# Whole-row norms block by block behind the projection ahead, an earlier unit matrix, and the last store in halves

**Trace summary.** The page is one execution under the profiler, slowest core; times in us unless marked ns, Lnnn a source line. Parts: engine busy times, 40 slices in busy tenths (PEclk is TensorE's granted clock), DMA queues, the critical chain, the costliest instruction groups (busy, mean ns, idle before and its releaser), DMA issues. The chain is left out here.

```text
span 3624.6 us, 47366 instructions
## 1 busy us (share of the span) xinstructions
PE 3411.2 (94%) x19255; PEld 3017.9 (83%) x19255; DVE 2607.2 (72%) x4526; ACT 1400.1 (39%) x1883; POOL 827.5 (23%) x534
## 2 busy tenths in 40 slices
PE   7999998999999999999999899789989899999998
PEld 6968678899999998788887786779989898888886
DVE  3356544268868796788887497449898797788887
ACT  4324542232322475333333445333332575333333
POOL 0000000003333231243332000002444331233332
PEclk9999999999999999999999899889999999999999
DMA  4212123259989899899997120217888799999996
GB/s 130 80 36 70 47 93 106 82 175 325 319 275 337 279 342 336 329 349 361 360 364 279 53 70 6 99 64 237 295 300 280 260 353 333 339 362 362 358 360 236
DMA packets 373517, 855.62 MB, mean 236 GB/s; under 512 B 22513, under 2 KB 237345, under 8 KB 340146
## 3 DMA queue, kind: packets, MB, share of 16 engines
q1 hardware_dynamic: 299570, 584.12, 46.1%
q0 software_dynamic: 73728, 268.47, 20.5%
HBM read 746.58 MB, written 105.93 MB: 235 GB/s over the span
## 5 line engine op out<-in xcount | busy, mean ns | idle before, releaser
L292 PE MATMUL ps<-ht_hi,parts 128*128 128x384 f32 (+1 forms) x5008 | 1383.9, 353 | 53.9 <-DVE parts L275 49.6
L292 PEld LDWEIGHTS ps<-ht_hi,parts 128*128 128x128 f32 x5008 | 933.2, 192 | 101.0 <-DVE parts L275 55.6
L275 DVE TENSOR_TENSOR parts<-ring,parts 128x2048 fp32r<-128x2048 f32 (+1 forms) x317 | 724.1, 2285 | 387.1 <-ACT parts L267 386.8
L267 ACT ACTIVATE parts<-ring 128x2048 fp32r<-128x2048 f32 (+1 forms) x317 | 606.3, 1913 | 842.8 <-PE ps L1375 676.1
L292 PE MATMUL ps<-ht_lo,parts 128*128 128x384 f32 (+1 forms) x2504 | 875.7, 350 | 0.0
L1735 POOL DMA_INDIRECT scr<-in_p_rows_u,cst x256 | 432.4, 1689 | 975.5 <-DVE scr L1613 644.3
L320 ACT ACTIVATE scr<-ps 128x384 f32<-128x384 f32 (+2 forms) x497 | 244.2, 504 | 1024.6 <-PE ps L292 971.2
L1735 POOL DMA_INDIRECT scr<-in_peer_v,cst x256 | 375.4, 1466 | 765.9 <-DVE xres L1630 618.6
L1375 PE MATMUL ps<-parts,ht_lo 128*128 128x512 f32 x2304 | 529.0, 390 | 6.5 <-DVE ht_lo L1699 6.5
L1375 PE MATMUL ps<-parts,ht_hi 128*128 128x512 f32 x2304 | 529.3, 391 | 4.5 <-DVE ht_hi L1699 4.5
L1375 PEld LDWEIGHTS ps<-parts,ht_lo 128*128 128x128 f32 x2304 | 433.8, 188 | 96.8 <-DVE ht_lo L1699 6.9
(11 more groups left out here) (236 smaller groups left out, 2504.6 us busy)
## 6 DMA issues: line engine op xcount, KB each, us to landing
ring<-in_peer_u SPq DMA_DIRECT2D x128, 1024.0 KB, 8.1
ring<-in_peer_v SPq DMA_DIRECT2D x128, 1024.0 KB, 7.7
hbuf<-scr SPq DMA_DIRECT2D x128, 384.0 KB, 7.7
gbuf<-scr SPq DMA_DIRECT2D x96, 512.0 KB, 8.5
scr<-gbuf SPq DMA_DIRECT2D x64, 768.0 KB, 9.6
scr<-hbuf SPq DMA_DIRECT2D x64, 768.0 KB, 12.0
ring<-in_w_in SPq DMA_DIRECT2D x35, 1024.0 KB, 5.3
scr<-in_w_ada SPq DMA_DIRECT2D x48, 512.0 KB, 9.5
```

The lines of the kernel that those rows point to most:

```text
L267: e.activation(halves(m)[0], slot_view(m)[:, 0:units[m][0]], ACT.Copy).then_inc(A.sem, A.up(("hi", m)))
L275: e.tensor_tensor(lo, slot_view(m)[:, 0:units[m][0]], hi.bitcast(F32), ALU.subtract).then_inc(V.sem, V.up(("lo", m), ("slot", m)))
L292: ins = e.matmul(ps, l, r, start=(i == 0), stop=(i == n - 1))
```

**Timings so far.**

| what | value |
|---|---|
| median of three runs | 3629.63 us |
| the profiled execution, its own time | 3626.34 us |
| its span in the profile | 3624.6 us |
| TensorE matmuls busy | 3411.2 us (94%) |
| VectorE busy | 2607.2 us (72%) |
| ScalarE busy | 1400.1 us (39%) |
| mean bandwidth of the DMA engines | 236 GB/s |

**Computes.**

```python
def first_block(x, ...):
    h = rmsnorm(x, norm_mix_g[l])                    # norm 1 of whole rows
    proj = h @ w_in[l]
    ...                                              # gated linear attention, window attention
    x = x + merged @ w_out[l]
    x = x + peer_layer(rmsnorm(x, norm_ffn_g[l]), w_peer_q[l], ...)      # norm 2
    return x

def second_block(x, ...):
    h = rms_norm(x, g_mix[l]) * (1.0 + scale1) + shift1                  # norm 3
    proj = h @ w_in[l]
    ...                                              # sparse attention, forgetting attention
    x = x + gate1 * (mixed @ w_out[l])
    h2 = rms_norm(x, g_ffn[l]) * (1.0 + scale2) + shift2                 # norm 4
    x = x + gate2 * peer_ffn(h2, w_peer_q[l], ...)
    return rms_norm(x, g_final)                      # last norm

def rms_norm(x, g):
    return x * lax.rsqrt(jnp.mean(x * x, axis=-1, keepdims=True) + EPS) * g
```

**Patch.** Each norm gets a root of its own for each block, with waits of its own. The two norms ahead of the layers of experts run their first blocks in between the last quarter (s = 3) of the projection ahead; the third norm runs between the last additions to x, and its projection takes each block as soon as that block is split. Projections with tokens as columns can start on the first 256 tokens. In the first norm, x of block 0, the gain and the unit matrix are sent first, and the rest of the constants behind the first weight unit. The last norm scales and stores each block when it is ready; the last block in two halves of 512 columns, with two of GpSimd's additions now on VectorE.

```diff
+        def cols_by_half(e, w, wv, keys, tag, *names):
+            banks = [bank(w, key) for key in keys]
+            for t in range(2):
+                tk = slice(256 * t, 256 * t + 256)
+                w.wait_ge(*at_point("ht", tag, 2 * t + 1))
+                for i, key in enumerate(keys):
...
+                    matmuls(e, banks[i][:, tk], [x for cc in range(NC) for x in three(
+                        wv[0][:, cc, cols], wv[1][:, cc, cols], HTh[:, cc, tk], HTl[:, cc, tk])], *done)
...
-            def act_root(self, e, w):
-                for b in range(NB):
-                    for name in self.rows[b]:
-                        w.wait_ge(*at_point(*name))
...
-                root_act(e, w, self.tag, self.ss)
...
+            def squares(self, e, w, b):
...
+            def root(self, e, w, b):
+                w.wait_ge(*at_point("mean", self.tag, b))
+                e.activation(self.ss[:, b:b + 1], self.ss[:, b:b + 1], ACT.Sqrt).then_inc(A.sem, A.up(("root", self.tag, b)))
...
+            def row(self, e, w, b):
+                ss = self.ss[:, b:b + 1]
+                w.wait_ge(*at_point("root", self.tag, b))
+                e.reciprocal(ss, ss).then_inc(V.sem, V.up())
...
+                ins = e.scalar_tensor_tensor(out=h, in0=X[:, b, :], scalar=ss, in1=self.gain, op0=ALU.mult, op1=ALU.mult)
...
+            def act_behind(self, e, w):
+                for b in range(NB):
+                    self.squares(e, w, b)
+                    self.root(e, w, b)
+                    if b >= 2:
+                        self.high(e, w, b - 2)
+                for b in (2, 3):
+                    self.high(e, w, b)
+
+            def dve_behind(self, e, w, put):
+                put(0)
+                put(1)
+                self.mean(e, w, 0)
+                self.row(e, w, 0)
+                put(2)
+                self.mean(e, w, 1)
+                self.row(e, w, 1)
+                self.mean(e, w, 2)
+                self.row(e, w, 2)
+                put(3)
+                self.low(e, w, 0)
+                self.mean(e, w, 3)
+                self.row(e, w, 3)
+                for b in (1, 2, 3):
+                    self.low(e, w, b)
...
@@ join_pe, and in the same way mixed_pe with norm_p2
                 for blk in range(NB):
                     rows_major(e, w, ("wo", s, blk), v, 256, blk, *([("used", m)] if blk == NB - 1 else []))
+                    if s == 3 and blk >= 2:
+                        norm_p1.turn(e, w, blk - 2)
+            norm_p1.turn(e, w, 2)
+            norm_p1.turn(e, w, 3)
@@ join_dve, and in the same way mixed_dve with norm_p2
+            norm_p1.dve_behind(e, w, lambda blk: joined(e, w, 3, blk))
@@ Peer.pe
-                self.norm.pe(e, w)
-                w.wait_ge(*at_point("ht", self.norm.tag))
...
+                    if s == 0:
+                        cols_by_half(e, w, v, [(tag, "qp", 0), (tag, "qp", 1)], self.norm.tag, ("used", m))
@@ the third norm
+        def norm2_dve(e, w):
+            norm_2.mean(e, w, 0)
+            norm_2.row(e, w, 0)
+            for b in (2, 3, 4, 5):
+                peer1.added(e, w, b)
+            norm_2.mean(e, w, 1)
+            norm_2.row(e, w, 1)
+            for b in (6, 7):
+                peer1.added(e, w, b)
+            norm_2.mean(e, w, 2)
+            norm_2.low(e, w, 0)
+            norm_2.row(e, w, 2)
+            norm_2.mean(e, w, 3)
+            norm_2.low(e, w, 1)
+            norm_2.row(e, w, 3)
+            norm_2.low(e, w, 2)
+            norm_2.low(e, w, 3)
         def mixers_pe(e, w):
-            w.wait_ge(*at_point("ht", "n2"))
+            for b in range(2):
+                norm_2.turn(e, w, b, (2 * b, 2 * b + 1))
...
                 for blk in range(NB):
+                    w.wait_ge(*at_point("ht", "n2", blk))
                     rows_major(e, w, (name, s, blk), v, n, blk, *([("used", m)] if blk == NB - 1 else []))
+                    if (name, s) == ("m2", 0) and blk < 2:
+                        norm_2.turn(e, w, blk + 2, (2 * blk + 4, 2 * blk + 5))
@@ the last norm
         def final_dve(e, w):
+            peer2.gated(e, w, 2)
+            peer2.gated(e, w, 3)
+            final_mean(e, w, 0)
+            final_row(e, w, 0)
+            for b in (4, 5, 6):
+                peer2.gated(e, w, b)
+            peer2.add_gated(e, w, 6)
+            peer2.gated(e, w, 7)
+            final_mean(e, w, 1)
+            peer2.add_gated(e, w, 7)
+            final_row(e, w, 1)
+            final_mean(e, w, 2)
+            final_mean(e, w, 3)
+            final_row(e, w, 2)
+            final_row(e, w, 3)
...
@@ sp_program
-            sp_load_x(e, w)
+            sp_load_x(e, w, 0)
+            sp_row(e, "mix_gain", at_(0, D), row("norm_mix_g"))
+            sp_small(e, "ident", cst[:, 0:128], inp["cst"][:, 0:128])
+            for b in (1, 2, 3):
+                sp_load_x(e, w, b)
+            load(e, w, 0)
             s = dm_cst
-            e.dma_start(cst[:, :], inp["cst"]).then_inc(s.sem, s.up(("cst",), by=16))
-            sp_row(e, "mix_gain", at_(0, D), row("norm_mix_g"))
-            for m in range(R + 1):
+            e.dma_start(cst[:, 128:], inp["cst"][:, 128:]).then_inc(s.sem, s.up(("cst",), by=16))
+            for m in range(1, R + 1):
                 load(e, w, m)
```

More of the change, by code:

```diff
@@ L303, in cols_major @@
                 ("ps", key), *names)
+        def cols_by_half(e, w, wv, keys, tag, *names):
[4 more added lines that the diff above has]
+                for i, key in enumerate(keys):
+                    cols = slice(128 * i, 128 * i + 128)
+                    done = [("ps", key)] if t else []
+                    if i == len(keys) - 1 and t:
+                        done.extend(names)
+                    matmuls(e, banks[i][:, tk], [x for cc in range(NC) for x in three(
+                        wv[0][:, cc, cols], wv[1][:, cc, cols], HTh[:, cc, tk], HTl[:, cc, tk])], *done)
         def rows_major(e, w, key, wv, n, blk, *names):
@@ L360, in __init__ @@
                 self.sq = at_(o + 4 + 2 * D, D)
-            def pe(self, e, w):
-                for b in range(NB):
[L364 to L368, removed]
-            def act_root(self, e, w):
-                for b in range(NB):
-                    for name in self.rows[b]:
-                        w.wait_ge(*at_point(*name))
[L374 to L377, removed]
-                root_act(e, w, self.tag, self.ss)
@@ L380, in act @@
[L380 to L390, removed]
-                w.wait_ge(*at_point(*self.ready))
[L392 to L408, removed]
@@ new lines, in turn @@
+            def turn(self, e, w, b, banks=None):
+                w.wait_ge(*at_point("row", self.tag, b))
+                h = self.hb[b % 2]
+                for j0 in (0, 4):
+                    key = (self.tag, b, j0)
+                    names = [("ps", key), ("turned", self.tag, b)] if j0 else [("ps", key)]
+                    ps = bank(w, key) if banks is None else take_bank(w, banks[j0 // 4], key)
+                    for j in range(4):
+                        ins = e.transpose(ps[:, j * 128:(j + 1) * 128], h[:, (j0 + j) * 128:(j0 + j + 1) * 128], ident)
+                    ins.then_inc(P.sem, P.up(*names))
@@ new lines, in squares @@
+            def squares(self, e, w, b):
+                for name in self.rows[b]:
+                    w.wait_ge(*at_point(*name))
+                w.wait_ge(*A.now())
+                e.activation(self.sq, X[:, b, :], ACT.Square, accum_out=self.ss[:, b:b + 1]).then_inc(
+                    A.sem, A.up(("squares", self.tag, b)))
+            def root(self, e, w, b):
+                w.wait_ge(*at_point("mean", self.tag, b))
+                e.activation(self.ss[:, b:b + 1], self.ss[:, b:b + 1], ACT.Sqrt).then_inc(A.sem, A.up(("root", self.tag, b)))
@@ new lines, in high, with mean @@
+            def high(self, e, w, b):
+                for j0 in (0, 4):
+                    k = (self.tag, b, j0)
+                    put_hi(e, w, k, HTh[:, j0:j0 + 4, b * 128:(b + 1) * 128], psum(k).rearrange("p (k t) -> p k t", k=4))
+            def mean(self, e, w, b):
+                ss = self.ss[:, b:b + 1]
+                w.wait_ge(*at_point("squares", self.tag, b))
+                e.tensor_scalar(ss, ss, 1.0 / D, EPS, ALU.mult, ALU.add).then_inc(V.sem, V.up(("mean", self.tag, b)))
@@ new lines, in row @@
+            def row(self, e, w, b):
+                ss = self.ss[:, b:b + 1]
+                w.wait_ge(*at_point("root", self.tag, b))
+                e.reciprocal(ss, ss).then_inc(V.sem, V.up())
+                w.wait_ge(*at_point(*self.ready))
+                if b >= 2:
+                    w.wait_ge(*at_point("turned", self.tag, b - 2))
+                if b == 2 and self.kept:
+                    w.wait_ge(*at_point("row_kept", self.tag))
+                w.wait_ge(*V.now())
+                h = self.hb[b % 2]
```

(196 more changed lines are left out.)

16 lines of the change are left out of this document (3 added, 13 removed).

**After the run.** The kernel now needs 0.76% less time.

| what | before | after |
|---|---|---|
| median | 3628.64 us (4 runs, 3625.6 to 3630.16) | 3601.49 us (4 runs, 3595.71 to 3604.5) |
| ratio to before | | 0.9924, 95% interval 0.9912 to 0.9937 |
| the profiled execution, its own time | 3626.34 us | 3599.81 us |
| its span | 3624.6 us | 3598.0 us |

What follows compares the result with a forecast made beforehand. TensorE was taken to set the pace (94% busy), with its stops at whole-row norms on the path. Gains of 35 us, less 2 to 3 for halves and stalls, gave 3629.6 - 32.6 = 3597 us, range 3588 to 3611.

Steps and rivals of the forecast that it cites:

- TensorE's stops at the norms lie on the path: At the three inner norms, matmuls are held back 15.1, 19.4 and 19.2 us, and no other work fills these stretches.
- The first projection ends about 9 us earlier: At the start: about 9 us won, as unit matrix and gain no longer wait for the whole table.
- Norm 2 gives 8 to 9: Norm at 633 us, ahead of the first layer of experts: 8 to 9 us won, partly from the clock.
- The granted clock, which was to fall less: At the norm of 633 us: a clock that falls less supplies part of the 8 to 9 us.
- Norm 4 gives 7: Norm at 2372 us: 7 us won, since additions keep VectorE the limit and the last projection waits for a turn.
- 2 to 3 us for halves and stalls: Deducted from the gains of 35 us: matmuls in halves and transposes that stall the projection cost 2 to 3 us.
- Norm 3 gives 7 to 8: Norm at 2003 us: 7 to 8 us won; the first block runs early, but block 3's split still comes late.
- a gain at a norm reaches the end: Behind each norm: what is gained should reach the end, as later stages start earlier with the same work.
- The forecast's case for a slower kernel: Stalled projections and early restart meeting unsplit weights at lower clock lose some 6 us at two norms: 3642 us, chance 0.03.
- At the end, 2.5: Kernel's end: four multiplies of 4.87 us stand together; only the last block should stay, worth 2.5 us.

**Why the total came out in the range, and which step missed.**

The main cause of the gain is that TensorE stands still for less time at norms 2 and 4 (ahead of the two layers of experts) and at the start. With norms 2 and 4 alone put back, the kernel took 3615.01 us instead of 3601.49, so these two carry 13.5 of the 27.15 us. The first projection's result comes 10.35 us earlier in the trace, and the kernel before with norm 1's part alone gained 5.3 us (1.8 to 10.2). The end behind the last matmul is 3.46 us shorter by the two traces; no run separates it. Norm 3 adds 0.5.

The lead, below, is how much earlier an instruction starts than in the kernel before; a gain at a place is the rise of the lead there.

The forecast was 3597 us with a range of 3588 to 3611; measured were 3601.49. Point by point:

- **TensorE's stops at the norms lie on the path.** It held: with norms 2 and 4 put back, the stops of 15 and 19 us returned, and the time rose by 13.5 us.
- **The first projection ends about 9 us earlier.** It ended 10.35 us earlier in the changed kernel. The forecast's reason, that the unit matrix and the gain no longer wait for the whole table, is only part of it: before, the table let VectorE go at 10.49, but the wait that ended last ahead of its first row was the one for the first weight unit's split, until 14.98. In the changed kernel that split stands behind the rows, and the first row starts at 7.55 instead of 16.12. No run separates the two. What of this reaches the end is less sure than the forecast put it: with norm 1's part alone the kernel took 3621.82 us where the kernel before took 3627.12, a gain of 5.3 (1.8 to 10.2).
- **Norm 2 gives 8 to 9.** It gave 6.9 by the lead (15.3 to 22.2 us). The stop shrank by 8.9 us, as forecast, but the projection ahead ended 1.5 us later for the transposes in it (lead 13.85 at its last matmul), and the next one, which runs in halves, lost 0.5. The granted clock, which was to fall less, did so only within the stop (1.00 against 0.77), where TensorE does nothing but turn rows; over the next projection it was 0.87 before and after. One more wait lay in the stop: block 2's row waits for GpSimd's copy of block 0, and this copy for a store of x. Before, the store was issued at 611.15 and the copy started at 622.72, when its row was there; now the store was issued at 595.84 and its landing was what released the copy, at 603.08. That held VectorE for 1.53 us, as its timeline shows:

```profile
604.20 1.28 DVE L425 SCALAR_TENSOR_TENSOR scr<-xres,scr 128x1024 f32<-128x1024 f32 x1 [1.53 <-POOL xres L1805]
```

- **Norm 4 gives 7.** It gave 5.9: 8.2 at the stop, less 2.3 in the projection ahead, which waited for the transposes put into it. The forecast had set aside 2 to 3 us for halves and stalls at all places together; the stalls at norms 2 and 4 alone came to 3.7.
- **Norm 3 gives 7 to 8. This is the step that failed: it gave 0.5.** The head start itself was there, and larger than forecast: counted from the end of the matmuls ahead of the norm, those of the projection's first weight unit were over 10.2 us sooner. What failed is that a gain at a norm reaches the end because the stages behind it start earlier with the same work. The forecast counted what norm and first unit need, and not what the second unit needs. Its split stood, in the order of ScalarE and VectorE, behind the angles of the rotary tables, and these waited for positions that are sent only when the last block is split. Before, that chain of some 10 us ran behind the first unit's matmuls. After, 6.2 us of it were bare: TensorE paused that long and then ran the second unit partly at the lower clock, 14.15 us instead of 10.70. With the second unit's split alone moved ahead of the angles the pause was gone, the clock was at 1.00 over 8.5 us of that unit, and the kernel took 3593.15 us; with norm 3 alone put back as before it took 3600.21, no more than with the change. The forecast's case for a slower kernel had named just this, an early restart that meets weight units not yet split at a lower clock, but its price had not been put into the sum.
- **At the end, 2.5.** It was 3.46.

With these sizes the sum is 10.35 + 6.9 + 0.5 + 5.9 + 3.46 = 27.1, close to the measured 27.15; that it fits so well is partly luck. With what the runs with parts of the change measured, 5.3 for norm 1 and 13.5 for norms 2 and 4, it would be 22.8. That the total came within 4.5 us of the forecast, with norm 3 some 7 us short, is luck in part too: the start and the end gave 2.3 us more than forecast. Between the norms the lead also rose by 5.0 us in the window attention and fell by 5.5 in other stretches (2.1 in the first layer of experts, 2.0 in the second block's mixers, 1.4 in the second layer of experts), which no part of the change explains; at the end of the span it was 26.6.

The Trainium skill, Perfetto Trace Analysis, section Tensor Engine Instruction (MATMUL, LD_WEIGHTS), says that ScalarE and VectorE take their instructions strictly in order. The trace agrees: ScalarE stood idle for 6.38 us ahead of the sines of the rotary tables, with the second unit's split next in its order behind them; moved ahead of them, the same split (1.49 us) ran right behind the norm's last copy.

**What to carry to other kernels.**

When a stage is made to start earlier, follow the engine through the second and third piece of work behind it as well: each needs its own inputs, and their preparation may have been hidden by the wait that is taken away. On engines that work in order, put the preparation of the next weights ahead of anything that waits for a small transfer. And compare starts of the same instruction in two traces place by place: it shows which part of a change paid, even where the total is as forecast.

**What the runs showed of the hardware.**

The granted clock can fall to its lower level at places that the change does not touch, and this moves several microseconds. In the window attention the kernel before lost time in two stretches (0.96 and 0.91), the changed kernel in none; with norm 1's part alone it was 0.96 and 0.91 in two stretches at nearly the same lead, with norms 2 and 4 put back 0.91 in one, with norm 3 put back 0.96 and 0.91, and with the second unit's split moved 0.91 in two. From the first projection to behind the window attention the lead rose by 5.0 us with the change, by 1.8 where one stretch was slow, and by 0.4 at most where two were. The Trainium skill, TensorE: Matmul & The Clock Gate, Part 1, says that the gate's watch on TensorE runs freely and does not start anew with a kernel, so that the number of slow matmuls differs from run to run. Executions of one kernel agree: the mean granted clock was 0.967 to 0.971 over 13 of the kernel before, and 0.971 to 0.974 over four of the changed one. So 5 us in one trace, even where all else is equal, are no proof of a cause.

The lower clock is also part of what a pause costs: behind the 6.2 us at norm 3, the granted clock was 0.60 over the next 8.85 us, and unit 2 lost 3.45 us to it, more than half of the pause again.
